# The convolution's channel sums: added on GpSimd ahead of one TensorE product each, in place of four products

**Trace summary.** The page is one execution under the profiler, slowest core; times in us unless marked ns, Lnnn a source line. Parts: engine busy times, 40 slices in busy tenths (PEclk is TensorE's granted clock), DMA queues, the critical chain, the costliest instruction groups (busy, mean ns, idle before and its releaser), DMA issues.

```text
span 1489.3 us, 39853 instructions
## 1 busy us (share of the span) xinstructions
PE 1403.9 (94%) x17570; PEld 1151.0 (77%) x17570; DVE 1323.4 (89%) x1315; ACT 1104.7 (74%) x1032; POOL 123.7 (8%) x162
## 2 busy tenths in 40 slices
PE   9999999999999999899999999999999898798786
PEld 7788878888788888697777788788877776766563
DVE  3999997555669999899999999999999999999997
ACT  4797755544458766688888878888878988978884
POOL 2411025000143001100000000000000000000001
PEclk9999999999999999999999999999999999999898
DMA  9654558456554637899999999999999999999993
GB/s 315 243 170 157 180 193 269 139 170 239 171 183 141 196 127 266 325 352 386 412 409 395 411 407 395 411 406 402 410 405 412 411 407 411 410 403 410 411 393 133
DMA packets 141347, 464.85 MB, mean 312 GB/s; under 512 B 8234, under 2 KB 10410, under 8 KB 126800
## 3 DMA queue, kind: packets, MB, share of 16 engines
q1 hardware_dynamic: 138960, 457.21, 80.4%
q0 software_dynamic: 1920, 4.55, 1.0%
q10 hardware_dynamic: 288, 0.48, 0.1%
HBM read 460.79 MB, written 2.89 MB: 311 GB/s over the span
## 4 chain that ended last, share of the span: by engine, by line
PE 52%; DVE 34%; DMA 5%; issue 5%; ACT 3%; POOL 1%; DVEq 0%; ACTq 0%
PE ps L869 16%; PE ps L870 16%; PE ps L871 16%; DVE w_lo L2284 14%; DVE w_lo L2287 7%; DMA stage<-in_moe_w_up 2%; PE ps L975 2%; DVE w_lo L1754 2%; ACT w_hi L1663 2%; DMA stage<-in_w_in 1%; DVE arena L1871 1%; DVE arena L1882 1%; POOL x L796 1%; DVE arena L2302 1%; DVE arena L2322 1%
## 5 line engine op out<-in xcount | busy, mean ns | idle before, releaser
L869 PE MATMUL ps<-arena,w_hi 128*128 128x128 f16 (+7 forms) x3952 | 564.5, 214 | 15.0 <-issue 10.1
L870 PE MATMUL ps<-arena,w_hi 128*128 128x128 f16 (+7 forms) x3952 | 564.3, 214 | 7.7 <-issue 7.7
L871 PE MATMUL ps<-arena,w_lo 128*128 128x128 f16 (+7 forms) x3952 | 564.3, 214 | 5.1 <-issue 5.1
L869 PEld LDWEIGHTS ps<-arena,w_hi 128*128 128x128 f16 x3952 | 386.1, 99 | 27.7 <-issue 15.8
L871 PEld LDWEIGHTS ps<-arena,w_lo 128*128 128x128 f16 x3952 | 386.2, 99 | 13.7 <-issue 8.3
L870 PEld LDWEIGHTS ps<-arena,w_hi 128*128 128x128 f16 x3952 | 386.2, 99 | 12.8 <-issue 4.8
L869 PE MATMUL ps<-xhl,w_hi 128*128 128x264 f16 x1088 | 300.4, 276 | 8.9 <-DVE xhl L1812 3.6
L871 PE MATMUL ps<-xhl,w_lo 128*128 128x264 f16 x1088 | 300.3, 276 | 0.0
L870 PE MATMUL ps<-xhl,w_hi 128*128 128x264 f16 x1088 | 300.3, 276 | 0.0
L1754 DVE SCALAR_TENSOR_TENSOR w_lo<-stage,w_hi 128x2048 f16<-128x2048 f32 (+1 forms) x94 | 209.1, 2246 | 80.9 <-ACT w_hi L1359 80.8
L1359 ACT ACTIVATE w_hi<-stage 128x2048 f16<-128x2048 f32 (+1 forms) x94 | 172.2, 1853 | 75.2 <-PE ps L871 62.0
(11 more groups left out here) (339 smaller groups left out, 1973.7 us busy)
## 6 DMA issues: line engine op xcount, KB each, us to landing
stage<-in_moe_w_up SPq DMA_DIRECT2D x64, 1024.0 KB, 14.0
stage<-in_moe_w_down SPq DMA_DIRECT2D x48, 1024.0 KB, 14.4
stage<-in_w_in SPq DMA_DIRECT2D x43, 1024.0 KB, 5.3
stage<-in_moe_w_gate SPq DMA_DIRECT2D x34, 1024.0 KB, 10.0
mixer_only<-in_moe_w_up SPq DMA_DIRECT2D x32, 1024.0 KB, 13.6
arena<-in_moe_w_gate SPq DMA_DIRECT2D x32, 1024.0 KB, 13.5
mixer_only<-in_moe_w_gate SPq DMA_DIRECT2D x23, 1024.0 KB, 13.5
mixer_only<-in_moe_w_down SPq DMA_DIRECT2D x16, 1024.0 KB, 14.3
```

The source lines that it names most:

```text
L869: mm(out, ah, bh, start=start, stop=False, skip_group_check=True)
L870: mm(out, ah, bl, start=False, stop=False, skip_group_check=True)
L871: return mm(out, al, bh, start=False, stop=stop, skip_group_check=True)
```

**Starting point.**

| what | value |
|---|---|
| time, median of 3 runs | 1490.56 us (1490.37 to 1490.85) |
| span of the profiled execution | 1489.3 us |
| PE (TensorE matmul) busy | 1403.9 us, 94% |
| DVE (VectorE) busy | 1323.4 us, 89% |
| ACT (ScalarE) busy | 1104.7 us, 74% |
| POOL (GpSimd) busy | 123.7 us, 8% |
| chain that ended last | PE 52%, DVE 34%, DMA 5%, issue 5%, ACT 3%, POOL 1% |

**Computes.**

```python
glu = u_val * jax.nn.sigmoid(u_glu)
c, new_conv = causal_depthwise_conv(glu, prev_conv, conv_w[l], conv_b[l])   # width 31, 512 channels
y_b = jax.nn.silu(layer_norm(c, conv_ln_g[l], conv_ln_b[l])) @ w_br_conv[l]

def layer_norm(x, g, b):
    mu = jnp.mean(xf, axis=-1, keepdims=True)
    var = jnp.mean(jnp.square(xf - mu), axis=-1, keepdims=True)
    y = (xf - mu) * lax.rsqrt(var + LN_EPS) * g.astype(jnp.float32) + b.astype(jnp.float32)
```

**Change tried.** GpSimd adds the four tiles of `conv` into one tile, and the four tiles of `conv_sq` into another, with three dependent adds of 128 x 264 float32 for each. The sums lie in two tiles of `z` that nothing else holds at that point. TensorE waits for each sum and makes one product of it. GpSimd reaches the new code after it has packed the last state rows of the layer.

```diff
+        conv_sum, conv_sq_sum = z[:, C4, :], z[:, C4 + 1, :]
...
+            def channel_sums(l, tiles, total, i):
+
+                at = (2 * l + i) * (C4 - 2)
+                for j in range(1, C4):
+                    if j > 1:
+                        pool.wait_ge(S["csum_part"], at + j - 1)
+                    t = G.tensor_tensor(total, tiles[:, 0, :] if j == 1 else total, tiles[:, j, :], ALU.add)
+                    t.then_inc(S["csum_part" if j < C4 - 1 else "csum_ready"], 1)
+
...
+                pool.wait_ge(S["cw_ready"], l + 1)
+                pool.wait_ge(S["conv_done"], (l + 1) * (DT + 1))
+                channel_sums(l, conv, conv_sum, 0)
+                pool.wait_ge(S["csq_done"], l + 1)
+                channel_sums(l, conv_sq, conv_sq_sum, 1)
                 read_out(pool, ("so", l))
...
                     if s == 11:
 
-                        pe.wait_ge(S["cw_ready"], l + 1)
-                        for nm, src in (("cmean", conv), ("csq", conv_sq)):
+                        for i, (nm, src) in enumerate((("cmean", conv_sum), ("csq", conv_sq_sum))):
                             empty(pe, (nm, l))
-                            if nm == "cmean":
-                                pe.wait_ge(S["conv_done"], (l + 1) * (DT + 1))
-                            else:
-                                pe.wait_ge(S["csq_done"], l + 1)
-                            for j in range(C4):
-                                t = mm(bank((nm, l))[:, 0:T], ones_b[:, :], src[:, j, :],
-                                       start=(j == 0), stop=(j == C4 - 1))
-                            t.then_inc(full_of((nm, l)), 1)
+                            pe.wait_ge(S["csum_ready"], 2 * l + i + 1)
+                            mm(bank((nm, l))[:, 0:T], ones_b[:, :], src, start=True, stop=True
+                               ).then_inc(full_of((nm, l)), 1)
```

More of the change, by code:

```diff
@@ L419, in trunk_kernel @@
             f_hi f_split gd_ready gs_ready mask_ready visits_ready sp_abs sp_exp sp_done x_pool zadd zsum_ready ld_x2 pool
-            xt_hi order_ready caps_set tri_ready gsel_ready onehot_ready rank_next e_hi e_split y_hi y_hi_b cm2_ready cvar_ready cstd_ready
+            xt_hi order_ready caps_set tri_ready gsel_ready onehot_ready rank_next e_hi e_split y_hi y_hi_b cm2_ready cvar_ready cstd_ready csum_part csum_ready
             z_start ld_gain var_tok std_tok shift_tok plain_tok gained_s rows_done_p rows_done_s""".split()
```

**Predicted.** TensorE was taken to bound layer 0 and VectorE's use of the sums layer 1, both hanging on the second sum's product. Resuming at 171.6 instead of 167.26 us loses 4.3 us per layer, 8.6 us total: 1499.3 us, between 1495.0 and 1503.5 us.

**After the run.** The edit cost 0.96% of the run time.

| kernel | time, median | ratio to before, 95% interval | span of the profiled execution |
|---|---|---|---|
| before | 1490.54 us (1490.37 to 1490.85) | | 1489.3 us |
| changed | 1505.75 us (1504.61 to 1506.96) | 1.0096 (1.0084 to 1.0108) | 1505.2 us |

What follows compares the result with a forecast made beforehand.

Steps and rivals of the forecast that it cites:

- Removing six of eight products per layer, at 0.22 us each, saves at most 1.3 us: Both layers: six of eight float32 products go, each occupying about 0.22 us, saving at most 1.3 us per layer.
- An add gets through only about when a low half ends; so the first ends near 165.2 us, the second near 167.9 us, and the last of six near 171.3 us: Layer 0, GpSimd's adds beside VectorE's two low halves (4.50 us): third ends near 168.7 us, sixth and hand-over by 171.3 us.
- TensorE's idle time could lower its clock; I give that little weight: TensorE's new idle time could lower its granted clock for a while, adding a few us; given little weight.
- the product's wrong price: The second sum's product, after the adds end at 171.3 us: 0.2 us, so TensorE resumes near 171.6 us.
- The sum has no term outside step 11: The forecast loss of 2 x 4.3 = 8.6 us comes only from the second sum's delay in each layer.
- Both layers lose alike, 4.3 us each, and nothing absorbs it: TensorE in layer 0 and VectorE in layer 1 each move 4.3 us later; nothing later absorbs the 8.6 us.
- If the adds are not held up, each layer loses 0.8 us: Strongest way to no real loss: adds end near 167.8 us, TensorE resumes at 168.0 us, time 1492.1 us; within 0.2%: 10%.

**Why the prediction was right in kind and too small.**

The forecast was 1499.3 us, 8.8 us slower; measured was 1505.75 us, 15.2 us slower, outside the range of 1495.0 to 1503.5 us. The main cause of the measured outcome: TensorE now waits in program order for GpSimd's adds, and GpSimd's first add is shut out while VectorE makes two low halves of weights (128 x 2048 elements each, 4.48 us together). That add took 4.86 us, and TensorE stood still for 5.52 us ahead of the first product and for 1.12 us ahead of the second. With those two low halves cut to 8 columns it took 0.74 us, and the kernel took 1494.51 us, 3.3 us above the kernel before in place of 15.2 us; the same cut on the kernel before changed nothing (1490.74 against 1491.19 us).

Point by point:

- *Removing six of eight products per layer, at 0.22 us each, saves at most 1.3 us.* The price was half of the true one. Each float32 product stands in the profile as two records, and the eight products of a layer are 16 records:

```profile
163.70 1.94 PE L1063 MATMUL ps<-arena,mixer_only 128*128 128x264 f32 x8
165.48 1.94 PE L1063 MATMUL ps<-z,mixer_only 128*128 128x264 f32 x8
167.26 0.28 PE L869 MATMUL ps<-xhl,w_hi 128*128 128x264 f16 x1
```

From 163.70 to 167.26 us they took 3.56 us, 0.445 us each, so six are 2.7 us per layer. They were of no use all the same: they were replaced by two waits of 5.52 and 1.12 us, longer than all eight.

- *An add gets through only about when a low half ends; so the first ends near 165.2 us, the second near 167.9 us, and the last of six near 171.3 us.* The hold-up was right, its order was not. The first add got past neither low half until both were done, and ended 0.54 us (the lag that was there already) less than 168.12 us, so at 167.6 us; the others then followed undisturbed, and the last ended at 171.6 us by the same reckoning. The forecast for the last add was only 0.3 us early, by luck: two wrong parts cancelled, as the first add ended 2.4 us later than forecast and the two behind it were 1.9 us quicker. The profile before had a row that fits better than the one chosen, a GpSimd copy of 12 columns that took 4.66 us beside two low halves of 4.49 us:

```profile
55.61 4.49 DVE L1754 SCALAR_TENSOR_TENSOR w_lo<-stage,w_hi 128x2048 f16<-128x2048 f32 x2
...
55.50 4.66 POOL L807 COPY arena<-arena 128x12 f32<-128x12 f32 x1 [10.27 <-ACT mixer_only L1510]
```

- *TensorE's idle time could lower its clock; I give that little weight.* This is the step that failed: it stood in the sum at nothing. The granted clock fell from 1.00 to 0.50 (2.4 to 1.2 GHz) while TensorE stood still, in both layers. The second sum's product then took 1.0 us until the next began. The forecast had 0.2 us; at the upper clock it took 0.52 to 0.55 us, so 0.3 us of the miss are the product's wrong price and 0.5 us the clock, in each layer. In layer 0, where TensorE sets the pace, 16 products behind it ran 0.22 us apart in place of 0.112 us, and the lag grew by 1.9 us up to the next norm; in layer 1 it grew by 0.4 us behind ten such products. By the rows the clock cost 2 x 0.5 + 1.9 + 0.4 us, some 3.3 us. With TensorE kept busy by idle products the clock stayed at 1.00, the add still took 4.86 us, and the kernel took 1502.47 us; against the kernel before on its chip the loss was 11.3 us in place of 15.2 us. The Trainium skill, "TensorE: Matmul & The Clock Gate", section "HAM oscillation", says that waits between bursts of products throw the array back to half its clock, so that the next burst starts slow; the trace agrees, with 0.50 granted from 168 to 176 us.
- *The sum has no term outside step 11.* Missed: one add of GpSimd's in layer 1's first norm. It came about 0.4 us later behind its forerunner than before, lost its turn to a low half and took 2.76 us, and the norm began 1.5 us later. Where VectorE was made to let that add pass, it took 0.74 us, and the kernel took 1504.68 us. The medians alone could not show an effect of this size; the rows do. Why the add comes later is open. The larger gap was there in all six kernels with the adds, and in neither of the two without them.
- *Both layers lose alike, 4.3 us each, and nothing absorbs it.* Right but for the size. The lag grew by 5.45 us in layer 0 and by 5.50 us in layer 1 over step 11, and the end of the span lagged by all of it.
- *If the adds are not held up, each layer loses 0.8 us.* Close in the step: with VectorE's two low halves cut to 8 columns, the next float16 product came 5.59 us behind the start of the first of them in place of 4.76 us. The whole came to 3.3 us and not 1.6 us, as a shorter spell of the lower clock and the late add were there too.

The sum as it turned out: 2 x 4.3 us as forecast, 2 x 0.3 us for the later end of the last add, 2 x 0.3 us for the price of the second product, some 3.3 us for the clock and 1.5 us for the late add make 14.6 us of the 15.2 us. The profiled executions differ by 15.9 us, of which 0.54 us were there ahead of the change.

That the adds by themselves do little harm is shown by a run that made them beside the eight products, on other data and unused: the first took 4.78 us, TensorE did not wait, and the kernel took 1493.71 us, 2.5 us slower. With the late add let through it took 1492.11 us, 1.1 us slower, which can't be told from no change.

**What to carry to other kernels.**

Ask what runs on VectorE at the very moment at which GpSimd is to begin, and take GpSimd's price from a row in such company: 0.74 us alone was 4.86 us here. Moving work off TensorE gains nothing where TensorE then waits for it in program order; the eight products of 0.445 us each stood in TensorE's way too, and were still cheaper than the wait. Give every new stop of TensorE of several us the price of its clock too, and look at the granted clock of the stretch before trusting the durations behind it.

**What the runs showed of the hardware.**

- A GpSimd add with inputs in SBUF and VectorE's low half (two SBUF inputs) exclude each other for whole instructions: 0.74 us became 4.86 us, and in the other order a low half of 2.29 us became 2.75 us. The Trainium skill, "SBUF — State Buffer", section "Who interferes with whom", says that a VectorE instruction with two SBUF inputs contends with a GpSimd one that reads SBUF, that the port pair which they share is an exclusive lock, and that the order of issue decides who blocks. The trace agrees with the blocking, but one wait spanned two VectorE instructions that ran back to back: the add began by the record at 163.26 us, between 163.04 us and about 165.2 us, the starts of the two, and was let in after the second. In the kernel before, an add recorded at 73.21 us was let in between two low halves; there the first low half (recorded at 72.57 us) had itself begun beside an add that ran until 73.13 us. What decides this is not shown.
- The lower clock outlasted its cause: TensorE was busy again from 172.24 us, and its products came at full pace only from about 176.9 us (the granted clock was 0.50 from about 166.6 to 176.8 us).
- A gap of some tenths of a us on an engine of 10% load cost 1.5 us, as it changed who came first.
